# Conditioning modulation in a streaming-encoder layer: the first four parts as column-tiled matmuls on TensorE

## The chip, the cores and the metric

The kernel runs on one core of a Trainium2 chip. The metric is the device time of one execution in microseconds. The time before is the median of three runs. One more execution was profiled; all rows of the trace below come from it.

## The reference

One post-norm layer on a sequence of 256 tokens with width 2048, in float32. A conditioning vector c gives six modulation vectors of 2048 columns each:

```
mod = silu(c) @ w_mod + b_mod                 # w_mod is 2048 x 12288, 100 MB
sh1, sc1, gt1, sh2, sc2, gt2 = split(mod, 6)
h = x * (1 + sc1) + sh1
proj = h @ w_in                               # 2048 x 5956, four mixers read it
mix = concat(rwkv7, sparse attention, chunk attention, retention) @ w_out
x = layer_norm(alpha * x + (1 + gt1) * mix)
h = x * (1 + sc2) + sh2
x = layer_norm(alpha * x + (1 + gt2) * (silu(dwconv(h @ w_gate)) * (h @ w_up)) @ w_down)
```

Nothing of the layer can start before sh1 and sc1, because h is the operand of every column of w_in.

## The kernel before

**The large products.** A weight is streamed from memory once, in chunks of 512 KB (128 partitions x 1024 float32) through a ring of four buffers (RAW). Each chunk n is split into a high and a low part: ScalarE writes WHI (`split_hi`, L500), VectorE writes WLO = RAW - WHI (`split_lo`, L787). h and later operands are split the same way (HHI, HLO). TensorE then makes three matmuls for each product: high by high, low by high, high by low. A w_in chunk is 24 matmuls with 256 moving columns. The SP queue loads chunk n when the split of chunk n-4 is done; ScalarE may overwrite WHI when TensorE has used chunk n-4.

**The modulation.** It is made in 12 parts of 1024 columns. A part is 16 weight rows of 512 KB: row t holds, for each of the 128 partitions p, the 1024 columns of weight line 16p + t. The pool queue loads the rows into a ring of four (MODR, L434 for the first four parts); row q waits for `mod_done` to say that row q-3 is consumed. VectorE consumes them: `mod_add` (L803, L806) multiplies row t by column t of CC (= silu(c), one value per partition) and adds it to ACC, in float32, 16 times per part. What is left is a sum over the 128 partitions, which TensorE makes in `mod_reduce`: eight matmuls with 128 columns of ACC as the stationary operand and a column of ones as the moving one, into eight columns of the bank M[3] (each shows as two passes in the trace). VectorE adds b_mod there (`mod_cols`, L814) and so has the values per column of h.

**The order at the start.** The first four parts are arranged so that part g holds 512 columns of sh1 and 512 of sc1: with it, four of the 16 tiles of h can be made. So there are four groups. After part g, VectorE makes h tiles 4g to 4g+3 (L846), ScalarE their high part (L524), VectorE their low part (L836), and TensorE can run the seven w_in chunks 7g to 7g+6 (`chunk_at`, GROUP_CHUNKS = 7), which accumulate the key, receptance, value and low-rank columns over the h tiles of that group. Meanwhile VectorE sums the 16 rows of part g+1 between its splits, in a fixed order: rows 0 and 1 beside h, then two rows and one split by turns. TensorE's own order is: the transposes of the parameter rows (PROW, L1406) and of x (L1413), then for n = 0 to 27 the reduction of part n/7 when n is a multiple of 7 (`first_parts`), and the two halves of chunk n (`w_in_half`). Parts 4 to 9 are summed on VectorE later, beside the rest of the w_in chunks and the mixers; two more beside the up product. The SP queue's first w_in load waits until ten rows are consumed.

**Banks.** TensorE writes eight PSUM banks, G[0..3] and M[0..3]. The first 28 chunks accumulate in all G banks and M[0] to M[2]; M[3] is free for the modulation.

Lines that the prediction's steps touch: L434 (row loads), L376 to L389 (SP loads), L500, L524, L516 (copies of the transposed x), L787, L803, L806, L814, L836, L846, L1373 (the helper `mm`, under whose line nearly all matmuls are recorded), L1406, L1413.

Of the kernel before, what the change touches and what calls it, by code (L numbers as in the profile page):

```python
# [11 lines left out]
D, T, P = 2048, 256, 128  # L12
KT = D // P
# [15 lines left out]
RING = 4  # L29
AHEAD = 3  # L30
# [39 lines left out]
GROUPS = 4  # L70
GROUP_CHUNKS = 7
FIRST_CHUNKS = (GROUPS - 1) * GROUP_CHUNKS
MODS_BESIDE_H = 2
# [91 lines left out]
def encoder_layer(nc, x, c, w_mod, b_mod, w_in, rwkv_mu, rwkv_w0, rwkv_w2, rwkv_a0, rwkv_a2, rwkv_g2,  # L165
# [7 lines left out]
    def sb(name, shape, off_kb, dt=f32):  # L173
        return nc.alloc_sbuf_tensor_at(name, shape, dt, offset=base + int(off_kb * 1024))
# [26 lines left out]
    KKN, TA = sb("KKN", [P, T], 150), sb("TA", [P, T], 151)  # L201
    CU, EP = sb("CU", [P, 2, 129], 152), sb("EP", [P, 2, 129], 153.0625)
    LT, DI, DT = sb("LT", [P, 4, P], 154.25), sb("DI", [P, 4, P], 156.25), sb("DT", [P, 4, P], 158.25)
    XI, ET = sb("XI", [P, 4, P], 160.25), sb("ET", [P, 4, P], 162.25)
    GTR, FTR = sb("GTR", [P, 4, P], 154.25), sb("FTR", [P, 4, P], 156.25)
    VTA = sb("VTA", [P, 2, GW], 164.25)
# [38 lines left out]
    def bc(ap, shape):  # L245

        return ap.unsqueeze(len(shape) - 1).broadcast_to(shape)
# [7 lines left out]
    S1, S2, RS = SM[:, 120:136], SM[:, 136:152], SM[:, 152:168]  # L255
    W4, T8, CSG, EPS = SM[:, 168:176], SM[:, 176:184], SM[:, 184:200], SM[:, 200:203]
    CCOL, CC4 = SM[:, 204:220], SM[:, 184:188]
    BST, MV = SM[:, 56:104], SM[:, 104:112]
    SCG, SHB, CONV = SM[:, 120:136], SM[:, 136:152], SM[:, 152:168]

    with ExitStack() as ctx:
        def sem(name):
            return ctx.enter_context(nc.semaphore(name))
# [31 lines left out]
        f_hi, f_lo = sem("f_hi"), sem("f_lo")  # L295
        out_ready, out_sent, scaled = [sem("out_ready0"), sem("out_ready1")], sem("out_sent"), sem("scaled")
        dve_own, zeroed, evac_lora = sem("dve_own"), sem("zeroed"), sem("evac_lora")


        EV = []  # L300
# [185 lines left out]
        def _(act):  # L486
# [27 lines left out]
            for r in range(8):  # L514
                act.wait_ge(xt_pe, r + 1)
                act.activation(XT[:, 2 * r:2 * r + 2, :], G[r % 4][:, :], ACT.Copy).then_inc(xt_act, 1)  # L516
            for n in range(AHEAD):
                split_hi(n)
            for kt in range(KT):
                if kt and kt % 4 == 0:  # L520
                    for n in range((kt // 4 - 1) * GROUP_CHUNKS, kt // 4 * GROUP_CHUNKS):
                        split_hi(n + AHEAD)
                act.wait_ge(h_new, kt + 1)
                act.activation(HHI[:, kt, :], HTMP[:, kt % 4, :], ACT.Copy).then_inc(h_hi, 1)  # L524

# [238 lines left out]
        def _(dve):  # L764
# [30 lines left out]
            def mod_add(m, t):  # L795

                q = m * KT + t
                dve.wait_ge(mod_in[t % RING], 16 * (q // RING + 1))
                a, w, ck = ACC[:, m % 2, :], MODR[:, t % RING, :], CC[:, t:t + 1]
                if t == 0:  # L800
                    if m >= 2:
                        dve.wait_ge(mod_sum, m - 1)
                    ins = dve.tensor_scalar(a, w, ck, None, ALU.mult)  # L803
                else:
                    dve.wait_ge(mod_done, q)
                    ins = dve.scalar_tensor_tensor(a, w, ck, a, ALU.mult, ALU.add)  # L806
                ins.then_inc(mod_done, 1)
# [15 lines left out]
            dve.wait_ge(c_in, 16)  # L823
            mark(dve.tensor_tensor(CC, CCOL, CSG, ALU.mult))
            settle()
            for t in range(KT):
                mod_add(0, t)
            dve.wait_ge(pcol_done, 3)
            mark(dve.tensor_scalar(OMU, PCOL[:, 0:14], -1.0, 1.0, ALU.mult, ALU.add))
            mark(dve.tensor_scalar(BMC[:, SC1:SH2], BMC[:, SC1:SH2], 1.0, None, ALU.add))  # L830
# [16 lines left out]
                                  MC[:, SH1 + kt:SH1 + kt + 1], ALU.mult, ALU.add).then_inc(h_new, 1)  # L847

            for g in range(GROUPS):
                mod_add(g + 1, 0)  # L850
                mod_cols(g)
                dve.wait_ge(mod_col, g + 1)
                for kt in (4 * g, 4 * g + 1):
                    h_new_tile(kt)
                for kt in (4 * g, 4 * g + 1):
                    h_split(kt, 0)
                for kt in (4 * g + 2, 4 * g + 3):
                    h_new_tile(kt)
                mod_add(g + 1, 1)
                for kt in (4 * g + 2, 4 * g + 3):  # L860
                    h_split(kt, 0)
                if g == 0:
                    for n in range(AHEAD):
                        split_lo(n)
                if g < GROUPS - 1:
                    for t in range(MODS_BESIDE_H, KT):
                        mod_add(g + 1, t)
                        if t % 2:
                            split_lo(g * GROUP_CHUNKS + t // 2 - 1 + AHEAD)

            def evac_in(b):

# [498 lines left out]
        def _(pe):  # L1371
# [23 lines left out]
            def mod_reduce(m, acc=ACC, at=0):  # L1395

                for q in range(8):
                    ins = mm(M[3][:, at + q:at + q + 1], acc[:, m % 2, q * P:(q + 1) * P], ONES[:, 0:1],
                             start=True, stop=True)
                ins.then_inc(mod_sum, 1)  # L1400
# [3 lines left out]
            pe.wait_ge(prow_in, 16 * 13)  # L1404
            for g, n in enumerate((122, 120, 96)):
                pe.transpose(M[g][:, 0:n], PROW[0:n, g, :], IDENT[0:n, 0:n]).then_inc(pcol_pe, 1)  # L1406
            pe.wait_ge(x_in, 32)
            for r in range(8):
                if r >= 4:
                    pe.wait_ge(xt_act, r - 3)  # L1410
                for q in range(4):
                    kt, t = 2 * r + q // 2, q % 2
                    ins = pe.transpose(G[r % 4][:, q * P:(q + 1) * P], X0[:, t, kt * P:(kt + 1) * P], IDENT)  # L1413
                ins.then_inc(xt_pe, 1)

            def first_parts(ms):
                for m in ms:
                    pe.wait_ge(mod_done, (m + 1) * KT)
                    if m:
                        pe.wait_ge(mod_col, m)  # L1420
                    mod_reduce(m)

            def w_in_half(n, half):

# [233 lines left out]
            turns = mod_turns()  # L1658
            for n in range(N0_OUT):
                if n <= FIRST_CHUNKS and n % GROUP_CHUNKS == 0:  # L1660
                    first_parts((n // GROUP_CHUNKS,))
                for half in range(2):
                    w_in_half(n, half)
                    if (n, half) in turns:
                        m = turns[n, half]
                        if n >= RW_TO:
                            pe.wait_ge(rw_act, UNITS * len(RW_ACT))
                        pe.wait_ge(mod_done, (m + 1) * KT)
                        pe.wait_ge(mod_col, m)
                        mod_reduce(m)  # L1670
                    u, stage = rw_stage(n, half)
                    kind, a = mix_step(n, half)
                    if (n, half) in SETUP:
                        setup(SETUP[n, half])
                    elif stage:
                        rwkv(u, stage)
                    elif kind == "indexer":
                        indexer(2 * a)
                        indexer(2 * a + 1)
                    elif kind == "attention":  # L1680
                        attention(*divmod(a, HEADS + 2))
                    elif kind == "retention":
                        retention(a)
                    elif kind == "norm":
                        norm_d(a)
                if n == RW_TO:
                    gate_a()
# [153 lines left out]
```

## Time and profile before

| | |
|---|---|
| median of three runs | 1508.18 us (1495.85 to 1513.52) |
| the profiled execution | 1511.2 us, span of its instructions 1509.4 us |
| TensorE matmuls (PE) | 1371.2 us busy, 91% of the span |
| TensorE weight loads (PEld) | 1264.5 us, 84% |
| VectorE (DVE) | 1026.0 us, 68% |
| ScalarE (ACT) | 557.7 us, 37% |
| GpSimd (POOL) | 150.0 us, 10% |
| DMA | 319.07 MB, mean 211 GB/s |
| mean granted TensorE clock | 0.943 of 2.4 GHz |

The engines run their own instruction streams in order and meet at semaphores. A busy share is an average over the whole span, and the stages of this kernel have different limits, so the rows further down are cut to stretches. Matmuls are pipelined: the duration of one contains the filling and emptying of the array, and the time that it costs its successor is the distance between two starts. A float32 matmul whose operands are not split shows as two passes.

### The profile page before, as it was taken

The numbers are of one execution on the slowest core, as the hardware profiler recorded it, in microseconds if no ns is written. First come the engines' busy times: TensorE is split into PE (matmuls) and PEld (weight loads), VectorE is DVE, ScalarE is ACT, GpSimd is POOL, SyncE is SP. The second block draws the span as 40 slices with busy tenths as digits, with TensorE's granted clock in tenths as the row PEclk, the third lists the DMA queues.
The fourth block names the chain that finished last, engine by engine and source line by source line (L and its number), as shares of the span: only waits on it lengthen the run. The fifth ranks groups of instructions, "written<-read, shape, count | busy, mean of one in ns | idle before, by whom it ended". The sixth has DMA issues, their size and how long they took to land.

```text
span 1509.4 us, 23866 instructions
## 1 busy us (share of the span) xinstructions
PE 1371.2 (91%) x9247; PEld 1264.5 (84%) x9247; DVE 1026.0 (68%) x1320; ACT 557.7 (37%) x771; POOL 150.0 (10%) x221
## 2 busy tenths in 40 slices
PE   1676689999999999997799999999999999999994
PEld 1666689999988767786799999999999998888883
DVE  4877797677788987556977776655556555545545
ACT  2222351213323443433344443444444444333331
POOL 3233110100010110100600000000000000000001
PEclk8778789699999999898899999999999999999997
DMA  9999885555465774755278776565565565766561
GB/s 321 326 326 325 312 274 163 178 169 180 155 195 173 259 236 150 298 181 154 87 266 303 251 263 209 165 184 156 178 196 181 179 188 189 247 198 194 182 204 60
DMA packets 142822, 319.07 MB, mean 211 GB/s; under 512 B 12110, under 2 KB 19616, under 8 KB 141728
## 3 DMA queue, kind: packets, MB, share of 16 engines
q1 hardware_dynamic: 114528, 213.23, 43.8%
q0 software_dynamic: 28224, 104.87, 20.4%
q8 instruction: 48, 0.79, 0.2%
q14 instruction: 22, 0.18, 0.0%
HBM read 315.97 MB, written 2.10 MB: 211 GB/s over the span
## 4 chain that ended last, share of the span: by engine, by line
PE 49%; DVE 2%; issue 0%; DVEq 0%
PE G L1373 49%; PE M L1373 0%; DVE X L1357 0%; DVE X L1366 0%; DVE X L1364 0%; DVE SM L1285 0%; DVE WLO L792 0%; DVE HLO L836 0%; DVE X L1340 0%; DVE SM L1342 0%; DVE ZT L1338 0%; DVE SM L1281 0%; DVE SM L1226 0%; DVE ACC L1276 0%; DVE SM L1361 0%
## 5 line engine op out<-in xcount | busy, mean ns | idle before, releaser
L1373 PE MATMUL G<-HHI,WHI 128*128 128x256 f32 x1856 | 543.3, 293 | 20.7 <-DVE WLO L787 9.1
L1373 PE MATMUL G<-HLO,WHI 128*128 128x256 f32 x1856 | 533.9, 288 | 0.0
L1373 PE MATMUL G<-HHI,WLO 128*128 128x256 f32 x1856 | 533.4, 287 | 0.0
L1373 PEld LDWEIGHTS G<-HHI,WHI 128*128 128x128 f32 x1856 | 365.6, 197 | 25.7 <-issue 18.8
L787 DVE TENSOR_TENSOR WLO<-RAW,WHI 128x1024 fp32r<-128x1024 f32 x210 | 256.4, 1227 | 167.9 <-ACT WHI L500 165.7
L1373 PEld LDWEIGHTS G<-HLO,WHI 128*128 128x128 f32 x1856 | 365.7, 197 | 0.6 <-issue 0.5
L1373 PEld LDWEIGHTS G<-HHI,WLO 128*128 128x128 f32 x1856 | 365.1, 197 | 0.0
L500 ACT ACTIVATE WHI<-RAW 128x1024 fp32r<-128x1024 f32 x210 | 221.7, 1060 | 362.9 <-PE G L1373 301.1
L792 DVE TENSOR_TENSOR WLO<-RAW,WHI 128x1024 fp32r<-128x1024 f32 x174 | 210.6, 1229 | 150.7 <-ACT WHI L506 150.7
L506 ACT ACTIVATE WHI<-RAW 128x1024 fp32r<-128x1024 f32 x174 | 180.0, 1054 | 198.8 <-PE G L1373 166.6
L806 DVE SCALAR_TENSOR_TENSOR ACC<-MODR,SM,ACC 128x1024 f32<-128x1024 f32 x150 | 191.9, 1279 | 31.3 <-DMA MODR<-in_w_mod_dram 28.1
L1373 PE MATMUL G<-WHI,FHI 128*128 128x512 f32 x352 | 136.9, 389 | 0.0
L1373 PE MATMUL G<-WLO,FHI 128*128 128x512 f32 x352 | 136.9, 389 | 0.0
L1373 PE MATMUL G<-WHI,FLO 128*128 128x512 f32 x352 | 136.9, 389 | 0.0
L1373 PE MATMUL G<-WHI,HHI 128*128 128x512 f32 (+1 forms) x256 | 102.3, 400 | 0.3 <-DVE WLO L787 0.3
L1373 PE MATMUL G<-WHI,HLO 128*128 128x512 f32 (+1 forms) x256 | 99.4, 388 | 0.0
L1373 PE MATMUL G<-WLO,HHI 128*128 128x512 f32 (+1 forms) x256 | 99.2, 388 | 0.0
L441 POOL DMA_DIRECT2D MODR<-in_w_mod_dram x96 | 51.0, 532 | 373.9 <-DVE ACC L806 348.6
L1373 PEld LDWEIGHTS G<-WHI,FLO 128*128 128x128 f32 x352 | 66.1, 188 | 13.8
L1373 PEld LDWEIGHTS G<-WHI,FHI 128*128 128x128 f32 x352 | 66.1, 188 | 13.8
L1373 PEld LDWEIGHTS G<-WLO,FHI 128*128 128x128 f32 x352 | 66.1, 188 | 13.5
L1373 PE MATMUL M<-CFT,ACC 128*128 128x1 f32 x192 | 31.3, 294 | 45.8 <-DVE ACC L806 44.3
(266 smaller groups left out, 1459.5 us busy)
## 6 DMA issues: line engine op xcount, KB each, us to landing
MODR<-in_w_mod_dram POOLq DMA_DIRECT2D x192, 512.0 KB, 5.8
RAW<-in_w_up_dram SPq DMA_DIRECT2D x176, 512.0 KB, 4.5
RAW<-in_w_in_dram SPq DMA_DIRECT2D x88, 512.0 KB, 5.4
RAW<-in_w_down_dram SPq DMA_DIRECT2D x88, 512.0 KB, 4.3
RAW<-in_w_out_dram SPq DMA_DIRECT2D x32, 512.0 KB, 4.2
X<-in_x_dram SPq DMA_DIRECT2D x2, 1024.0 KB, 9.4
XR<-in_x_dram POOLq DMA_DIRECT2D x2, 1024.0 KB, 6.7
out_dram<-X SPq DMA_DIRECT2D x4, 512.0 KB, 2.6
```

Source lines behind the costliest of these rows:

```text
L441: pool.dma_start(MODR[:, t % RING, :], wm[:, t, ds(m * MOD_W, MOD_W)])\
L500: act.activation(WHI[:, s, :, :], RAW[:, s, :, :], ACT.Copy).then_inc(hi_done, 1)
L506: act.activation(WHI[:, s, :, :], RAW[:, s, :, :], ACT.Copy).then_inc(hi_done, 1)
L787: dve.tensor_tensor(WLO[:, s, :, :], RAW[:, s, :, :], WHI[:, s, :, :].bitcast(f32), ALU.subtract).then_inc(lo_done, 1)
L792: dve.tensor_tensor(WLO[:, s, :, :], RAW[:, s, :, :], WHI[:, s, :, :].bitcast(f32), ALU.subtract).then_inc(lo_done, 1)
L806: ins = dve.scalar_tensor_tensor(a, w, ck, a, ALU.mult, ALU.add)
L1373: return pe.matmul(out_, l, r, start=start, stop=stop, skip_group_check=True)
```

## The change

The weight rows of the first four parts are no longer multiplied on VectorE. TensorE takes row t as the moving operand, in two halves of 512 columns, and as the stationary operand CW[:, t, :], which is column t of silu(c) repeated 32 times. The product sums over the 128 partitions at once and leaves 32 equal lines. Row t's half s writes lines 64 (t mod 2) + 32 s to + 32 of bank M[3], that is, one of four column quarters of the array, and accumulates over the eight rows of the same parity. After 16 rows ScalarE copies the bank to ROWS (`mod_rows`), and `group_reduce` makes the eight columns with ROWS as the stationary operand and SELC, a column with ones at two lines, as the moving one, which adds the two parities and turns lines to columns in one step.

TensorE's program issues the 16 rows of part 0 behind the PROW transposes, with the eight steps of x's transposes between rows 4 to 11, and those of part g+1 behind the 14 half chunks of group g: one row behind each, two behind the seventh and the last. `mod_done` for these rows is now counted by TensorE. VectorE makes CW and SELC once, and in groups 0 to 2 is left with the h tiles and splits. Part 4 and all later ones are summed on VectorE as before.

```diff
@@ -201,6 +201,7 @@
     KKN, TA = sb("KKN", [P, T], 150), sb("TA", [P, T], 151)
     CU, EP = sb("CU", [P, 2, 129], 152), sb("EP", [P, 2, 129], 153.0625)
     LT, DI, DT = sb("LT", [P, 4, P], 154.25), sb("DI", [P, 4, P], 156.25), sb("DT", [P, 4, P], 158.25)
+    CW, ROWS = sb("CW", [P, KT, 32], 158.25), sb("ROWS", [P, 512], 160.25)
     XI, ET = sb("XI", [P, 4, P], 160.25), sb("ET", [P, 4, P], 162.25)
     GTR, FTR = sb("GTR", [P, 4, P], 154.25), sb("FTR", [P, 4, P], 156.25)
     VTA = sb("VTA", [P, 2, GW], 164.25)
@@ -255,6 +256,7 @@
     S1, S2, RS = SM[:, 120:136], SM[:, 136:152], SM[:, 152:168]
     W4, T8, CSG, EPS = SM[:, 168:176], SM[:, 176:184], SM[:, 184:200], SM[:, 200:203]
     CCOL, CC4 = SM[:, 204:220], SM[:, 184:188]
+    SELC = SM[:, 220:222]
     BST, MV = SM[:, 56:104], SM[:, 104:112]
     SCG, SHB, CONV = SM[:, 120:136], SM[:, 136:152], SM[:, 152:168]
 
@@ -295,6 +297,7 @@
         f_hi, f_lo = sem("f_hi"), sem("f_lo")
         out_ready, out_sent, scaled = [sem("out_ready0"), sem("out_ready1")], sem("out_sent"), sem("scaled")
         dve_own, zeroed, evac_lora = sem("dve_own"), sem("zeroed"), sem("evac_lora")
+        c_wide, rows_act = sem("c_wide"), sem("rows_act")
 
 
         EV = []
@@ -514,12 +517,20 @@
             for r in range(8):
                 act.wait_ge(xt_pe, r + 1)
                 act.activation(XT[:, 2 * r:2 * r + 2, :], G[r % 4][:, :], ACT.Copy).then_inc(xt_act, 1)
-            for n in range(AHEAD):
+            def mod_rows(g):
+
+                act.wait_ge(mod_done, (g + 1) * KT)
+                act.activation(ROWS[:, :], M[3][:, :], ACT.Copy).then_inc(rows_act, 1)
+
+            for n in range(AHEAD - 1):
                 split_hi(n)
+            mod_rows(0)
+            split_hi(AHEAD - 1)
             for kt in range(KT):
                 if kt and kt % 4 == 0:
                     for n in range((kt // 4 - 1) * GROUP_CHUNKS, kt // 4 * GROUP_CHUNKS):
                         split_hi(n + AHEAD)
+                    mod_rows(kt // 4)
                 act.wait_ge(h_new, kt + 1)
                 act.activation(HHI[:, kt, :], HTMP[:, kt % 4, :], ACT.Copy).then_inc(h_hi, 1)
 
@@ -798,8 +809,8 @@
                 dve.wait_ge(mod_in[t % RING], 16 * (q // RING + 1))
                 a, w, ck = ACC[:, m % 2, :], MODR[:, t % RING, :], CC[:, t:t + 1]
                 if t == 0:
-                    if m >= 2:
-                        dve.wait_ge(mod_sum, m - 1)
+                    dve.wait_ge(mod_done, q)
+                    dve.wait_ge(mod_sum, m - 1)
                     ins = dve.tensor_scalar(a, w, ck, None, ALU.mult)
                 else:
                     dve.wait_ge(mod_done, q)
@@ -823,8 +834,9 @@
             dve.wait_ge(c_in, 16)
             mark(dve.tensor_tensor(CC, CCOL, CSG, ALU.mult))
             settle()
-            for t in range(KT):
-                mod_add(0, t)
+            dve.wait_ge(cf_in, 16)
+            dve.tensor_tensor(SELC, IDENT[:, 0:64:32], IDENT[:, 64:128:32], ALU.add).then_inc(c_wide, 1)
+            dve.tensor_copy(CW[:, :, :], bc(CC, (P, KT, 32))).then_inc(c_wide, 1)
             dve.wait_ge(pcol_done, 3)
             mark(dve.tensor_scalar(OMU, PCOL[:, 0:14], -1.0, 1.0, ALU.mult, ALU.add))
             mark(dve.tensor_scalar(BMC[:, SC1:SH2], BMC[:, SC1:SH2], 1.0, None, ALU.add))
@@ -847,7 +859,8 @@
                                   MC[:, SH1 + kt:SH1 + kt + 1], ALU.mult, ALU.add).then_inc(h_new, 1)
 
             for g in range(GROUPS):
-                mod_add(g + 1, 0)
+                if g == GROUPS - 1:
+                    mod_add(GROUPS, 0)
                 mod_cols(g)
                 dve.wait_ge(mod_col, g + 1)
                 for kt in (4 * g, 4 * g + 1):
@@ -856,17 +869,16 @@
                     h_split(kt, 0)
                 for kt in (4 * g + 2, 4 * g + 3):
                     h_new_tile(kt)
-                mod_add(g + 1, 1)
+                if g == GROUPS - 1:
+                    mod_add(GROUPS, 1)
                 for kt in (4 * g + 2, 4 * g + 3):
                     h_split(kt, 0)
                 if g == 0:
                     for n in range(AHEAD):
                         split_lo(n)
                 if g < GROUPS - 1:
-                    for t in range(MODS_BESIDE_H, KT):
-                        mod_add(g + 1, t)
-                        if t % 2:
-                            split_lo(g * GROUP_CHUNKS + t // 2 - 1 + AHEAD)
+                    for i in range(GROUP_CHUNKS):
+                        split_lo(g * GROUP_CHUNKS + i + AHEAD)
 
             def evac_in(b):
 
@@ -1404,8 +1416,9 @@
             pe.wait_ge(prow_in, 16 * 13)
             for g, n in enumerate((122, 120, 96)):
                 pe.transpose(M[g][:, 0:n], PROW[0:n, g, :], IDENT[0:n, 0:n]).then_inc(pcol_pe, 1)
-            pe.wait_ge(x_in, 32)
-            for r in range(8):
+
+            def x_tiles(r):
+                pe.wait_ge(x_in, 32)
                 if r >= 4:
                     pe.wait_ge(xt_act, r - 3)
                 for q in range(4):
@@ -1413,12 +1426,30 @@
                     ins = pe.transpose(G[r % 4][:, q * P:(q + 1) * P], X0[:, t, kt * P:(kt + 1) * P], IDENT)
                 ins.then_inc(xt_pe, 1)
 
-            def first_parts(ms):
-                for m in ms:
-                    pe.wait_ge(mod_done, (m + 1) * KT)
-                    if m:
-                        pe.wait_ge(mod_col, m)
-                    mod_reduce(m)
+            def mod_row(g, t):
+
+                if t == 0 and g:
+                    pe.wait_ge(mod_col, g)
+                q = g * KT + t
+                pe.wait_ge(mod_in[t % RING], 16 * (q // RING + 1))
+                for s in range(2):
+                    p0 = 64 * (t % 2) + 32 * s
+                    ins = mm(M[3][p0:p0 + 32, :], CW[:, t, :], MODR[:, t % RING, s * 512:(s + 1) * 512],
+                             start=t < 2, stop=t >= KT - 2)
+                ins.then_inc(mod_done, 1)
+
+            def group_reduce(g):
+                pe.wait_ge(rows_act, g + 1)
+                for q in range(8):
+                    ins = mm(M[3][:, q:q + 1], ROWS[:, q % 4 * P:(q % 4 + 1) * P], SELC[:, q // 4:q // 4 + 1],
+                             start=True, stop=True)
+                ins.then_inc(mod_sum, 1)
+
+            pe.wait_ge(c_wide, 2)
+            for t in range(KT):
+                mod_row(0, t)
+                if 4 <= t < 12:
+                    x_tiles(t - 4)
 
             def w_in_half(n, half):
 
@@ -1658,9 +1689,13 @@
             turns = mod_turns()
             for n in range(N0_OUT):
                 if n <= FIRST_CHUNKS and n % GROUP_CHUNKS == 0:
-                    first_parts((n // GROUP_CHUNKS,))
+                    group_reduce(n // GROUP_CHUNKS)
                 for half in range(2):
                     w_in_half(n, half)
+                    if n < FIRST_CHUNKS:
+                        g, i = divmod(2 * n + half, 2 * GROUP_CHUNKS)
+                        for t in range(KT * i // (2 * GROUP_CHUNKS), KT * (i + 1) // (2 * GROUP_CHUNKS)):
+                            mod_row(g + 1, t)
                     if (n, half) in turns:
                         m = turns[n, half]
                         if n >= RW_TO:
```

## Rows read from the trace of the kernel before

**Rows 1.** The page, busy tenths of TensorE in 40 equal slices

```profile
PE   1676689999999999997799999999999999999994
```

**Rows 2.** Windows of groups 0 to 2: length, engines' busy us, granted clock, DMA

```profile
51.52:88.34 36.82, 25.96 (x184) 25.70 (x185) 30.17 (x30) 7.11 (x8) 10.86 (x15) 0.78 0.98 354
88.34:126.29 37.95, 26.52 (x184) 26.07 (x185) 30.16 (x33) 8.80 (x11) 11.58 (x16) 0.81 0.89 316
126.29:165.70 39.41, 26.09 (x185) 25.83 (x185) 30.34 (x33) 8.80 (x11) 10.68 (x16) 0.76 0.95 337
```

**Rows 3.** Waits 51.52 to 165.70: us, times, longest

```profile
POOL MODR L434 <- DVE ACC L806: 65.2, 39, 4.8
...
PE M L1373 <- DVE ACC L806: 28.4, 3, 11.3
...
DVE ACC L806 <- DMA MODR<-in_w_mod_dram: 15.9, 13, 4.2
```

**Rows 4.** Timeline of TensorE, first turn: start, duration, instruction, idle before

```profile
73.63 0.28 PE L1373 MATMUL M<-HHI,WLO 128*128 128x256 f32 x1
82.73 3.58 PE L1373 MATMUL M<-CFT,ACC 128*128 128x1 f32 x16 [8.82 <-DVE ACC L806]
88.34 0.55 PE L1373 MATMUL G<-HHI,WHI 128*128 128x256 f32 x1 [2.04 <-DVE HLO L836]
```

**Rows 5.** Groups by form, VectorE, 51.52 to 165.70: busy us, mean ns, idle before

```profile
L806 DVE SCALAR_TENSOR_TENSOR ACC<-MODR,SM,ACC 128x1024 f32<-128x1024 f32 x44 | 56.4, 1282 | 17.4 <-DMA MODR<-in_w_mod_dram 15.9 <-DVE ACC L806 0.5
```

**Rows 6.** Timeline of TensorE, first matmuls of chunks 0, 1 and 2

```profile
51.52 0.58 PE L1373 MATMUL G<-HHI,WHI 128*128 128x256 f32 x1 [5.60 <-DVE WLO L787]
...
56.47 0.28 PE L1373 MATMUL G<-HHI,WHI 128*128 128x256 f32 x1
...
59.35 0.28 PE L1373 MATMUL M<-HHI,WHI 128*128 128x256 f32 x1
```

**Rows 7.** Timeline of TensorE, the gate matmuls

```profile
621.30 3.59 PE L1373 MATMUL M<-DGM,CFT 128*128 128x512 f32 x8
```

**Rows 8.** Timeline of TensorE, matmuls on 64 array rows, two heads

```profile
225.19 0.67 PE L1373 MATMUL M<-AR,BH 64*128 64x256 f32 x2 [1.36 <-DVE AR L950]
...
225.92 0.70 PE L1373 MATMUL M<-AR,BH 64*128 64x256 f32 x4
...
226.69 0.59 PE L1373 MATMUL M<-AR,BH 64*128 64x256 f32 x2
```

**Rows 9.** Timeline of TensorE, 64 array rows (MST,AR) and full array in turn

```profile
275.90 0.43 PE L1373 MATMUL M<-MST,AR 64*128 64x64 f32 x2
276.27 0.43 PE L1373 MATMUL M<-VTA,GTR 128*128 128x64 f32 x2
276.51 0.36 PE L1373 MATMUL G<-HHI,WHI 128*128 128x256 f32 x1
```

**Rows 10.** Timeline, a like copy and a like reduction

```profile
21.34 0.60 ACT L516 ACTIVATE XT<-G 128x512 f32<-128x512 f32 x1 [0.60 <-PE G L1413]
...
233.38 1.84 PE L1373 MATMUL M<-CFT,ACC 128*128 128x1 f32 x16
```

**Rows 11.** Timeline of the first part, all engines

```profile
12.04 0.72 POOL L434 DMA_DIRECT2D MODR<-in_w_mod_dram  x1 [7.54 <-DVE ACC L803]
...
18.76 1.28 DVE L806 SCALAR_TENSOR_TENSOR ACC<-MODR,SM,ACC 128x1024 f32<-128x1024 f32 x1 [0.33 <-DMA MODR<-in_w_mod_dram]
...
19.66 0.80 PE L1406 MATMUL M<-CFT,PROW 122*128 122x122 f32 x3 [19.66 <-DMA PROW<-in_b_mod_dram]
...
20.35 0.72 POOL L434 DMA_DIRECT2D MODR<-in_w_mod_dram  x1 [0.89 <-DVE ACC L806]
...
26.29 4.06 DVE L806 SCALAR_TENSOR_TENSOR ACC<-MODR,SM,ACC 128x1024 f32<-128x1024 f32 x3 [0.90 <-DMA MODR<-in_w_mod_dram]
...
42.34 3.58 PE L1373 MATMUL M<-CFT,ACC 128*128 128x1 f32 x16 [15.96 <-DVE ACC L806]
```

**Rows 12.** Window from 278 to 300, columns as in rows 2

```profile
278.00:300.00 22.00, 22.00 (x97) 20.91 (x97) 11.91 (x26) 5.45 (x21) 2.12 (x4) 0.50 0.62 196
```

## The prediction, made before the change was run

> **What bounds the kernel now.** The page's row of TensorE in 40 slices of 37.7 us comes first [rows 1]: it is 90% busy or more in nearly every slice from the seventh on, but only 10 to 80% in the first six. The change works inside the first five, so only the length of that stretch matters here: whatever is gained or lost before it ends moves the dense part behind it.
>
> Next, the windows cut at the moments when TensorE starts the w_in chunks 0, 7, 14 and 21, that is, group by group [rows 2]. The three groups took 36.82, 37.95 and 39.41 us, 114.18 us together. In each the DMA share is 0.89 to 0.98 and VectorE is busy about 30 us; TensorE is busy for only 26. So DMA and VectorE share the pace and TensorE has slack. The waits of the same stretch say where the slack lies [rows 3]: TensorE waited 28.4 us in three waits for the last sum into ACC, the pool queue waited 65.2 us for the sums to free its ring, and the sums themselves waited 15.9 us for their rows to land. The timeline shows one such turn [rows 4]: the last chunk's last matmul starts at 73.63, the reduction starts at 82.73 and takes 3.58 us, and the next chunk starts at 88.34.
>
> **What it removes.** Of the 64 row sums, 48 fall into these three groups [rows 5] (44 of one form at 1.28 us, the others are the first of a part): about 20 us of VectorE per group. It is left with some 10 of its 30 us and cannot pace it. TensorE's wait of about 9.5 us per group (28.4/3) goes with it. What is late next is TensorE itself, because the sums go there, in order, between its own matmuls.
>
> **What it adds to TensorE, per group.**
>
> Its chunks. A chunk is 24 matmuls; from 56.47 to 59.35 one took 2.88 us, while the first after a turn, 51.52 to 56.47, took 4.95 us [rows 6]; the granted clock, 0.78 over that group [rows 2], has its low part here. Seven chunks: 4.95 + 6 × 2.88 = 22.2; with the small stops seen (73.63 + 0.24 − 51.52 = 22.4) I take 22.4 us.
>
> Its rows. A weight row is two float32 matmuls of 512 columns. The nearest row is the gate matmul with a 512-column float32 operand: four of them are eight passes in 3.59 us, (3.59 − 0.59)/7 = 0.428 us per pass, two passes each [rows 7]. One row is four passes, 1.71 us one after the other. The two matmuls go to different column quarters of the array, and no row shows that. The nearest that does show two parts of the array is the head pair of the RWKV stage, where matmuls alternate between the upper and lower 64 array rows [rows 8]: one head's pair of blocks alone lasts from 225.19 to 225.92, 0.73 us, and the next stretch, with twice the instructions (four and four), lasts from 225.92 to 226.69, 0.77 us. Twice the work in the same time: the halves ran together. I take the same for quarters: 0.86 us per row, 16 rows 13.8 us. The ends are 0.86 and 1.71.
>
> The Trainium skill ("TensorE: Matmul & The Clock Gate", Measured speedup vs the span model) gives 2.38 times for three column tiles, not three; by that, an estimate, a row would take 1.08 us and a group 3.5 us more. No row here shows column tiles.
>
> The changes of shape. A pair of passes on 64 array rows, then full-array ones: from 275.90 to 276.27 is 0.37 us, against 0.24 from 276.27 to 276.51 where no shape changes behind the pair [rows 9]. So 0.12 us per change. Rows sit behind 14 half chunks, two changes each: 28 × 0.12 = 3.4 us. Ends: nothing and twice that.
>
> The Trainium skill ("TensorEngine Tiling (Array Packing)", Key Properties) says that changing the tiling mode drains the engine, which speaks against strewing rows between full-array matmuls; the 0.12 us agrees with it for row tiles.
>
> The turn. From the last row to the next chunk: ScalarE copies the row bank, 0.60 us as the like copy [rows 10], with two hand-overs 0.8; eight reducing matmuls, the same number as now, 1.84 us at full clock [rows 10] or 3.58 at half [rows 4]; then the columns, h and its split as now, 88.34 − 86.31 = 2.0 us. Together 4.6 to 6.4, I take 5.5. The copy is new on the path; the wait of ScalarE for the rows has only the HHI copies behind it, which cannot start earlier anyway.
>
> Sum: 22.4 + 13.8 + 3.4 + 5.5 = 45.1 us per group, 135.3 for three against 114.2: **+21 us**. The transfers of a group are 23 pieces of 0.524 MB, 12.1 MB, or 34 us at the 354 GB/s of the first window [rows 2]; they hide. The pool queue now waits for TensorE's rows, one per 2.6 us with four in the ring, about 10 us of cover against some 5 to 6 us from issue to use [rows 11] (the issue at 20.35 serves the sum at 26.29); I cost it at nothing, and up to 2 us a group if that cover fails.
>
> **The first group.** TensorE waits for the small parameter rows (PROW) until 19.66 [rows 11] before anything else in its program, and by then VectorE has begun its fifth row (18.76). So row 0 starts later and the ring of four stands full meanwhile. PROW itself may come earlier, since the rows that the pool queue issued from 12.04 on no longer compete with it; the fifth alone is 0.524 MB, and for 1 MB the gain is 3 us at the rate found below: 16.7 to 19.7. Then transposes 0.8, rows 0 and 1 at the low clock 1.7, pool issue 0.72, landing 3 to 5.2 (the upper as for the issue at 20.35; the lower an estimate, twice the 1.5 us that 0.524 MB take at that rate): row 4 is there at 22.9 to 28.1, 4 to 9 us later. From there transfers set the pace as now (16 pieces, 8.4 MB, from 18.76 to the reduction at 42.34 is 356 GB/s), so nothing is caught up. In the turn behind it VectorE no longer has a sum between h and the first splits (1.28 us [rows 5]), and the reduction may run warm: 0.5 to 2.3 back. Net +2 to +9, I take **+5**. The constants and the two wide copies that VectorE makes are ready before PROW. The 32 transposes of x move between rows 4 to 11, 0.2 us each, beside the transfers.
>
> Behind chunk 21 nothing changes: part 4's sums on VectorE, pool's later loads and the SP queue run as before, shifted.
>
> Total +26 us on the profiled execution's 1511.2, 1537; the median of the runs shown is 3 us lower, so I say **1534 us**. The forecast's own range: at the low end no cost of changing shape, short turns and +2 (40.8 per group, +10, 1518); at the high end twice the cost of changing shape, long turns and +9 (49.4 per group, +43, 1551).
>
> **Rivals.**
> *The quarters run one after the other.* 1.71 us per row: 58.8 per group, +62; the first group then hangs on TensorE (27 of rows, 6 of transposes, some 7 of changes and low clock behind 19) and ends about 16 later. 1511 + 78 − 3 = 1586. For: only row parts are seen to overlap, and they write different banks, these the same. Against: two independent parts of one array overlapped to the full. 14%.
> *Only the last pass of one overlaps the first of the other*, three pass times, 1.28 us: 51.8 per group, +41, +8 at the start: 1557. 10%.
> *The rows fit into TensorE's slack* (not slower). The place is the half chunk; it decides at (38.06 − 22.4 − 4.6)/16 = 0.69 us per row with its changes, against my 1.07. If a narrow pass streamed a column per cycle (0.43 per row), groups of 37.3 at most and 34 at least, where the transfers bound them, give −2 to −12, with +3: 1499 to 1509, I say 1506. For: 28.4 us of waiting. Against: the pass length is that of the moving columns, and nothing in it depends on the stationary width. 13%.
> *The clock.* From 278 to 300 TensorE was busy 22.00 us of 22 at the granted 0.50 [rows 12], so a busy engine can stay at 1.2 GHz. If rows and chunks did: 2 × (20.2 + 13.8) + 3.4 + 6.4 = 78 per group, 1636. 3%.
> The forecast keeps 60%.
>
> **The numbers.** One per cent, 15 us, is what a measurement of this kernel can tell from no change. Slower by more (over 1523): both overlap rivals, the clock, and four fifths of the forecast, with a little for the spread of runs: 0.73. Within: most of the slack rival and the low end of the forecast: 0.22. Faster: the transfer-bound corner, 0.05. The range 1505 to 1562 holds the forecast, the partial overlap and most of the slack rival.
>
> **What would show it.** The two matmuls of a row start together and the row takes 0.86 us; TensorE no longer waits for sums but is nearly full between turns; groups of 45 us; the DMA share falls to about 0.75; chunk 0 starts at about 56.5 and chunk 21 at about 192. Chunk 21 at or before 166 would make the prediction wrong, as would rows that start one after the other.

## The result, and the profile after

The changed kernel takes **1534.73 us** (median of four runs, 1527.98 to 1538.90) against 1508.47 us for the kernel before (four runs). The ratio is 1.0176, 95% interval 1.0111 to 1.0241: slower by 26 us. The profiled execution has a span of 1535.4 us, 26.0 more than the 1509.4 of before.

The page's slices of TensorE [rows 1] and of VectorE after. One slice is 38.4 us:

```profile
PE   4799889999999999999689999999999999999994
...
DVE  0222298758777887655987787655555555545545
```

TensorE now has 7 to 9 tenths in the second to fifth slices, and VectorE has 0 to 2 in the first five, where the sums stood. The early stretch is longer all the same. The windows of groups 0 to 2, from chunk 0 to 7, 14 and 21, columns as in [rows 2]:

```profile
56.91:100.79 43.88, 41.09 (x249) 26.45 (x249) 12.52 (x15) 7.67 (x9) 11.55 (x16) 0.93 0.87 311
100.79:143.31 42.52, 39.74 (x248) 25.92 (x249) 11.64 (x17) 9.36 (x12) 11.55 (x16) 0.94 0.80 282
143.31:190.99 47.68, 42.21 (x248) 27.02 (x249) 12.41 (x18) 9.36 (x12) 11.37 (x17) 0.89 0.80 269
```

Groups of 43.88, 42.52 and 47.68 us, 134.1 us together against 114.18 [rows 2]. VectorE is busy for 12 us of a group instead of 30, TensorE for 40 to 42 instead of 26, and the DMA share fell from between 0.89 and 0.98 to between 0.80 and 0.87. In the waits of this stretch (who, for whom; us, times, longest), the sums are gone from the list [rows 3] and TensorE is the one waited for:

```profile
POOL MODR L437 <- PE M L1385: 91.3, 38, 11.5
DVE WLO L798 <- ACT WHI L503: 77.8, 20, 8.3
...
PE M L1385 <- DMA MODR<-in_w_mod_dram: 2.7, 1, 2.7
```

Where TensorE's time goes is read from starts in its timeline, behind the first chunk of group 0:

```profile
64.68 0.39 PE L1385 MATMUL G<-HHI,WHI 128*128 128x256 f32 x1
...
66.30 1.05 PE L1385 MATMUL M<-MODR,CW 128*32 128x512 f32 x4
67.28 0.38 PE L1385 MATMUL G<-HHI,WHI 128*128 128x256 f32 x1
...
68.91 1.05 PE L1385 MATMUL M<-MODR,CW 128*32 128x512 f32 x4
69.89 0.38 PE L1385 MATMUL M<-HHI,WHI 128*128 128x256 f32 x1
```

From one chunk's start (64.68) to the next (69.89) are 5.21 us, against 2.88 for a chunk alone [rows 6]. So a place with a row costs (5.21 − 2.88)/2 = 1.17 us. The row's four passes are one entry, "x4", that lasts 1.05 us with its filling and emptying. Of the 14 places of a group two hold two rows ("x8").

The turn [rows 4], at the end of group 0:

```profile
94.99 1.06 PE L1385 MATMUL M<-MODR,CW 128*32 128x512 f32 x8
96.80 1.95 PE L1385 MATMUL M<-SM,ROWS 128*128 128x1 f32 x16 [0.74 <-ACT ROWS L523]
100.79 0.55 PE L1385 MATMUL G<-HHI,WHI 128*128 128x256 f32 x1 [2.04 <-DVE HLO L848]
```

The last two rows, eight passes, start at 94.99; the reduction starts 1.81 us later and the next chunk 3.99 us after that. The eight passes last as long as four: 1.06 us.

The start of part 0 [rows 11]:

```profile
17.62 0.80 PE L1418 MATMUL M<-CFT,PROW 122*128 122x122 f32 x3 [17.62 <-DMA PROW<-in_b_mod_dram]
18.35 3.56 PE L1385 MATMUL M<-MODR,CW 128*32 128x512 f32 x16
24.56 1.42 PE L1385 MATMUL M<-MODR,CW 128*32 128x512 f32 x4 [2.65 <-DMA MODR<-in_w_mod_dram]
...
50.21 1.95 PE L1385 MATMUL M<-SM,ROWS 128*128 128x1 f32 x16 [0.70 <-ACT ROWS L523]
```

PROW lands at 17.62 instead of 19.66, TensorE takes the four rows that had been waiting in 3.56 us, and then waits for the fifth, which it begins at 24.56 where VectorE had begun it at 18.76. The reduction starts at 50.21 instead of 42.34, and chunk 0 at 56.91 instead of 51.52. One more stop falls into group 2, where the SP queue also loads five constants of the later stages:

```profile
168.03 1.52 PE L1385 MATMUL M<-MODR,CW 128*32 128x512 f32 x4 [2.68 <-DMA MODR<-in_w_mod_dram]
```

So the 26 us are 5.4 before chunk 0 and 19.9 in the three groups. From chunk 21 to the end are 1344.4 us, against 1343.7 before. In other executions this last stretch takes 1328 to 1332 us, whatever the early stretch does (last section), so a median is uncertain by some 10 us, and the early stretch is read from the traces.

### The profile page after: what moved, and what is told of

It is laid out like the page before. It is cut to its first block, busy times and chain, and to the rows that moved or that the text cites. A ratio compares the mean times of both kernels' runs of the same rounds, so it can differ in the third digit from the quotient of the medians.

```text
span 1535.4 us, 24263 instructions
## 1 busy us (share of the span) xinstructions
PE 1432.7 (93%) x9503; PEld 1266.1 (82%) x9503; DVE 950.4 (62%) x1258; ACT 560.1 (36%) x775; POOL 149.6 (10%) x221
## 4 chain that ended last, share of the span: by engine, by line
PE 48%; DVE 2%; issue 0%; DVEq 0%
PE G L1385 48%; PE M L1385 0%; DVE X L1369 0%; DVE X L1378 0%; DVE X L1376 0%; DVE SM L1297 0%; DVE WLO L803 0%; DVE HLO L848 0%; DVE X L1352 0%; DVE SM L1354 0%; DVE ZT L1350 0%; DVE SM L1293 0%; DVE SM L1238 0%; DVE ACC L1288 0%; DVE SM L1373 0%
## 5 line engine op out<-in xcount | busy, mean ns | idle before, releaser
L817 DVE SCALAR_TENSOR_TENSOR ACC<-MODR,SM,ACC 128x1024 f32<-128x1024 f32 x90 | 114.9, 1277 | 1.7
L1385 PE MATMUL M<-MODR,CW 128*32 128x512 f32 x256 | 65.0, 671 | 10.6 <-DMA MODR<-in_w_mod_dram 10.6
```

The source lines that it names most:

```text
L1385: return pe.matmul(out_, l, r, start=start, stop=stop, skip_group_check=True)
```

## The experiments

All times of chunks are starts in the timeline of TensorE of the profiled execution, in us. "Rest" is from chunk 21 to the end of the span. Medians and ratios are against the kernel before, run on the same chip in the same session.

```
                     chunk 0  groups 0, 1, 2        sum     chunk 21  rest
before                 51.5   36.8   38.0   39.4    114.2    165.7   1343.7
after                  56.9   43.9   42.5   47.7    134.1    191.0   1344.4
E1 pairs               57.1   43.9   47.3   43.8    134.9    192.0   1329.6
E2 early               50.0   43.8   44.1   48.4    136.2    186.2   1331.6
E3 both                50.0   44.3   44.7   45.7    134.7    184.7   1329.7
E4 one quarter         64.2   54.7   54.7   54.6    164.0    228.2   1346.3
E5 ring 8              59.0   43.1   43.6   44.0    130.7    189.7   1339.1
E6 ring 8, pairs       58.8   35.9   36.6   37.0    109.4    168.2   1331.0
E7 ring 8, pairs,early 52.4   36.3   35.3   38.2    109.8    162.2   1328.3
E8 E7 + zero matmuls   52.4   36.0   35.9   36.1    108.0    160.4   1348.6
E9 before + ring 8     51.2   33.2   33.0   32.9     99.1    150.3   1331.8
E10 E7 again           52.2   35.6   36.4   37.0    109.1    161.3   1330.7
```

The theory under test (A): TensorE's own series of chunks, rows, changes of shape and turn sets a group. The rival (B): the ring of four, which TensorE frees late, starves the transfers, and they set it.

**E4, one quarter.** Both matmuls of a row go to one column quarter:

```diff
-p0 = 64 * (t % 2) + 32 * s
+p0 = 32 * (t % 4)
-start=t < 2, stop=t >= KT - 2
+start=t < 4 and s == 0, stop=t >= KT - 4 and s == 1
```

> Both matmuls of a row go to the same column quarter (which holds the sum of the two halves, so sh1 and sc1 are wrong): the same passes, places and transfers, but no overlap inside a row. Theory A: a row behind a half chunk takes 1.72 instead of 0.86 us, 14 places, +12 us per group and 0 to 4 at the start: 1570 to 1576 us. Theory B: TensorE has slack, at most +5 us in all, 1535 to 1540 us.

1569.1 us, ratio 1.0407 (1.0329 to 1.0485): just below the forecast. The groups are 10.8, 12.2 and 6.9 us longer than in the changed kernel, whose third holds the stop at 168.03; for the first two the forecast of 12 holds. Chunk 0 starts 7.3 us later, where 0 to 4 were forecast. A row behind a half chunk and the next chunk's first matmul, in the timeline of TensorE:

```profile
81.21 1.90 PE L1385 MATMUL M<-MODR,CW 128*32 128x512 f32 x4
83.05 0.39 PE L1385 MATMUL M<-HHI,WHI 128*128 128x256 f32 x1
```

1.84 us from the row's start to the next chunk's, where the changed kernel needs 0.98 (66.30 to 67.28 above). The difference, 0.86, is two of the four passes at 0.43. So the two quarters of a row run at the same time in the changed kernel, and TensorE has no slack that would hide their running in turn.

**E1, pairs.** The rows stand in pairs behind whole chunks:

```diff
-if n < FIRST_CHUNKS:
-    g, i = divmod(2 * n + half, 2 * GROUP_CHUNKS)
-    for t in range(KT * i // (2 * GROUP_CHUNKS), KT * (i + 1) // (2 * GROUP_CHUNKS)):
+if n < FIRST_CHUNKS and half == 1:
+    g, i = divmod(n, GROUP_CHUNKS)
+    for t in range(2 * (8 * i // GROUP_CHUNKS), 2 * (8 * (i + 1) // GROUP_CHUNKS)):
```

> Rows of a part are put in pairs behind whole chunks: seven places per group instead of fourteen, two rows at a place (four at the last). Theory A (TensorE's own series sets the group: chunks 22.4, 0.86 us per pass group of up to four quarters, 0.30 per place for the changes of shape, turn 4.75): 22.4 + 8 x 0.86 + 7 x 0.30 + 4.75 = 36 us per group, held up by transfers to 36 to 39 instead of 42.5 to 47.7 now; 1508 to 1517 us. Theory B (the pool queue waits for TensorE's rows, so a ring of four and the transfers set the group): pairs free the ring in bursts, groups stay at 43 to 46, 1530 to 1540 us.

1526.6 us, ratio 1.0165 (1.0089 to 1.0240). The groups did not become shorter: 43.9, 47.3, 43.8. In the timeline of group 0 (entries with rows, then the turn):

```profile
66.64 1.06 PE L1385 MATMUL M<-MODR,CW 128*32 128x512 f32 x8
...
70.69 1.84 PE L1385 MATMUL M<-MODR,CW 128*32 128x512 f32 x8
...
89.45 1.85 PE L1385 MATMUL M<-MODR,CW 128*32 128x512 f32 x8
92.29 1.05 PE L1385 MATMUL M<-MODR,CW 128*32 128x512 f32 x4 [0.99 <-DMA MODR<-in_w_mod_dram]
94.28 1.05 PE L1385 MATMUL M<-MODR,CW 128*32 128x512 f32 x4 [0.94 <-DMA MODR<-in_w_mod_dram]
96.02 2.85 PE L1385 MATMUL M<-SM,ROWS 128*128 128x1 f32 x16 [0.70 <-ACT ROWS L523]
100.91 0.55 PE L1385 MATMUL G<-HHI,WHI 128*128 128x256 f32 x1 [2.04 <-DVE HLO L848]
```

The second pair, at 66.64, takes 1.06 us for eight passes: two rows cost TensorE what one does. But others stretch to 1.84 and 1.85, because the second row of the pair comes late, and the last two rows of the part come one by one, each behind its transfer, until 94.28. The waits of the three groups add up to this (TensorE's weight loads are the first instruction of a row, so they carry it):

```profile
PEld M L1385 <- DMA MODR<-in_w_mod_dram: 22.5, 19, 3.6
```

The ring hands over a row only when one of four is free, so TensorE's series became shorter and the rows' arrival took its place at once. Theory A's number for this kernel was wrong; theory B's 43 to 46 us holds for two of the three groups, and the median lies between the two forecasts.

**E5, ring of eight**, the other arrangement as in the changed kernel. Four more row buffers lie where the first mixer's columns come later (the semaphores of the rows, which follow, are left out here):

```diff
+MODX = sb("MODX", [P, RING, MOD_W], 104)
+def row_at(q):
+    return (MODR if q % 8 < RING else MODX)[:, q % RING, :]
...
-if q >= RING:
-    pool.wait_ge(mod_done, q - RING + 1)
+if q >= 2 * RING:
+    pool.wait_ge(mod_done, q - 2 * RING + 1)
...
```

> As the changed kernel, but the rows of the first four parts go through a ring of eight buffers instead of four. Theory A (with one row behind each half chunk TensorE's own series sets the group, the ring only its few stops): three groups together 126 to 130 us instead of 134.1, chunk 21 at 182 to 187, 1515 to 1530 us. Theory B (the ring of four is the limit already): three groups 114 to 122 us, chunk 21 at 171 to 179.

1525.6 us, ratio 1.0123 (1.0073 to 1.0173). Windows of the three groups:

```profile
59.00:102.10 43.10, 40.28 (x248) 25.99 (x249) 12.54 (x15) 7.67 (x9) 11.57 (x16) 0.94 0.91 307
102.10:145.80 43.70, 40.90 (x249) 26.27 (x249) 11.71 (x17) 9.36 (x12) 11.57 (x16) 0.93 0.80 286
145.80:189.70 43.90, 41.13 (x248) 26.47 (x249) 12.33 (x18) 9.36 (x12) 8.49 (x13) 0.93 0.72 242
```

43.1, 43.7 and 43.9 us: theory A's case, just above its upper end. The stop of group 2 is gone, which is the whole gain of 3.4 us. Chunk 0 starts 2.1 us later (PROW lands at 20.67 instead of 17.62, with eight rows and not four issued at the start), so chunk 21 at 189.7 is only 1.3 us earlier, and later than the 182 to 187 forecast. In the groups TensorE is busy for 40 to 41 of 43 to 44 us, and the DMA share falls to 0.72. With one row per half chunk TensorE sets the group, not the ring.

**E6, pairs and the ring of eight.**

> Pairs behind whole chunks and the ring of eight. Theory A (pairs alone gained nothing because the ring of four then was the next limit, 43 to 47 us a group, close under TensorE's): groups of 36 to 39 us, three together 108 to 117, chunk 21 at 166 to 174, 1498 to 1518 us. If the transfers themselves or the waits between chunks were what held the pairs: 128 to 135 us together, as before.

1501.0 us, ratio 1.0004 (0.9968 to 1.0041):

```profile
58.80:94.70 35.90, 33.12 (x249) 25.60 (x249) 12.53 (x15) 7.68 (x9) 11.55 (x16) 0.93 0.95 340
94.70:131.20 36.50, 33.76 (x248) 25.99 (x248) 11.57 (x17) 9.36 (x12) 11.55 (x16) 0.92 0.92 335
131.20:168.20 37.00, 33.19 (x248) 25.36 (x249) 12.34 (x18) 9.37 (x12) 8.49 (x13) 0.92 0.90 312
```

36 to 37 us per group, as forecast from TensorE's series (36), and 25 us off the sum. The first pair of group 0:

```profile
63.65 1.06 PE L1390 MATMUL M<-MODR,CW 128*32 128x512 f32 x8
```

Its eight passes take 1.06 us; the rows are there when TensorE comes to them. E1, E5 and E6 together: either step alone gains 3.4 us at most, both gain 25. The two limits lay one under the other.

**E2, the early start.** The PROW transposes move behind row 5:

```diff
-pe.wait_ge(prow_in, 16 * 13)
-for g, n in enumerate((122, 120, 96)):
-    pe.transpose(M[g][:, 0:n], PROW[0:n, g, :], IDENT[0:n, 0:n]).then_inc(pcol_pe, 1)
...
 for t in range(KT):
     mod_row(0, t)
-    if 4 <= t < 12:
-        x_tiles(t - 4)
+    if t == 5:
+        pe.wait_ge(prow_in, 16 * 13)
+        for g, n in enumerate((122, 120, 96)):
+            pe.transpose(M[g][:, 0:n], PROW[0:n, g, :], IDENT[0:n, 0:n]).then_inc(pcol_pe, 1)
+    if 6 <= t < 14:
+        x_tiles(t - 6)
```

> Part 0 starts before the parameter rows are there: their three transposes move behind row 5, the transposes of x to rows 6 to 13. Theory A: row 4 is summed at about 19 instead of 24.6, chunk 0 starts at 48 to 50 instead of 56.9, nothing after it changes: 1526 to 1529 us. Theory B for the first group (its transfers set it, the late start is made up): chunk 0 at 55 or later, 1533 to 1536 us.

1519.8 us, ratio 1.0130 (1.0037 to 1.0223). Part 0 in the timeline:

```profile
10.67 1.92 PE L1385 MATMUL M<-MODR,CW 128*32 128x512 f32 x4 [10.67 <-DMA MODR<-in_w_mod_dram]
13.63 5.83 PE L1385 MATMUL M<-MODR,CW 128*32 128x512 f32 x16 [1.04 <-DMA MODR<-in_w_mod_dram]
...
20.93 0.51 PE L1451 MATMUL M<-CFT,PROW 122*128 122x122 f32 x3
...
41.95 1.95 PE L1385 MATMUL M<-SM,ROWS 128*128 128x1 f32 x16 [0.70 <-ACT ROWS L523]
50.01 0.58 PE L1385 MATMUL G<-HHI,WHI 128*128 128x256 f32 x1 [6.11 <-DVE WLO L798]
```

Rows start at 10.67 as on VectorE before, PROW is transposed at 20.93, chunk 0 starts at 50.0: 6.9 us earlier than in the changed kernel and 1.5 earlier than before. The cause of the first group's loss is so shown: TensorE's order, which put a wait for small transfers ahead of the first row. 4.8 us of it are left at chunk 21. The median is 15 us below that of the changed kernel, and below the 1526 to 1529 forecast; what goes beyond the 4.8 us lies behind chunk 21, where this profile has 1331.6 us and not 1344.4.

**E3, pairs and early.**

> Pairs and the early start together. Theory A: the two gains add, about 7 + 22: chunk 21 at 155 to 165, 1500 to 1510 us, level with the kernel before or a little faster. Theory B: at most the smaller of them, 1525 or more.

1528.8 us, ratio 1.0180 (1.0112 to 1.0248). Chunk 21 at 184.7: the early start's gain alone, since the pairs have none without the ring. The forecast of 1500 to 1510 failed as E1's did, and theory B's 1525 or more holds.

**E7, pairs, ring of eight and early.**

> Pairs, ring of eight and the early start. Theory A: chunk 0 at 47 to 50, three groups 108 to 117 us, chunk 21 at 157 to 166, so level with the kernel before (165.7) or up to 8 us ahead: 1490 to 1508 us. If the ring was not the limit: chunk 21 at 178 to 185, as with pairs and early start alone.

1495.2 us, ratio 0.9966 (0.9929 to 1.0003). Chunk 0 starts at 52.4, later than the 47 to 50 forecast. The groups take 109.8 us together, and chunk 21 starts at 162.2, 3.5 us ahead of the kernel before: level, as forecast.

**E8, zero matmuls in the turn**, added to E7. ZER is a tile of zeros that VectorE makes at the start.

```diff
+if g:
+    for q in range(4):
+        mm(G[0][:, 0:256], ZER[:, :], CFT[:, 0:256])
...
```

> As the one before, with four float32 matmuls of a zero stationary (they add nothing) behind the reductions of groups 1 to 3, where TensorE waits 2 us for h. If the short stop of a turn is what lowers the clock of the next chunks: the first chunk after a turn takes 3 to 3.5 us instead of about 5, 2 us per group less where TensorE is the limit, chunk 21 at 152 to 160. If it is not the stop, or the transfers bind: no difference to the one before.

1503.8 us, ratio 0.9988 (0.9942 to 1.0033). The timeline of the turn behind group 0:

```profile
84.40 1.95 PE L1392 MATMUL M<-SM,ROWS 128*128 128x1 f32 x16 [0.74 <-ACT ROWS L529]
86.21 2.51 PE L1392 MATMUL G<-CFT,ZER 128*128 128x256 f32 x8
88.39 0.55 PE L1392 MATMUL G<-HHI,WHI 128*128 128x256 f32 x1
```

The stop is filled, from 86.21 until the chunk starts, but the clock did not stay up: the granted clock is 0.80 while the zeros run and 0.70 in the chunk behind them, and 0.54 and 0.90 at the next turn. Up to its pair of rows chunk 7 takes 4.15 us (88.39 to 92.54) and chunk 14 takes 3.48, against 4.29 and 5.28 in E7 and 5.38 and 4.44 in E10, which is E7 once more. One of the two lies in the 3 to 3.5 us forecast. The groups are 1.1 to 1.8 us shorter in sum, while E7 and E10 differ by up to 1.2 in single groups. So the zeros did not keep the clock at full level, and whether they help at all is not shown; other data were not tried.

**E9, the kernel before with the ring of eight.** The same edit of the ring, with the sums on VectorE.

> The kernel before (sums on VectorE) with the ring of eight. Theory A (before, VectorE's 30 us, its stops for rows that had not landed and the turn made the 38 us): groups of 34.5 to 36.5 us, three together 103 to 110 instead of 114.2, chunk 21 at 154 to 162, 1495 to 1503 us: as much as the ring gave the changed kernel's paired form, so what made that form level was the ring and not TensorE. Rival (the stops were the transfers' own rate, not the ring): 112 to 116 together, no difference to the kernel before.

1483.3 us, ratio 0.9898 (0.9855 to 0.9941): it beats the kernel before and the changed one. The windows of the groups:

```profile
51.20:84.40 33.20, 26.07 (x185) 25.81 (x185) 29.98 (x30) 7.10 (x8) 10.86 (x15) 0.81 1.01 365
84.40:117.30 32.90, 26.46 (x184) 26.17 (x184) 30.11 (x33) 8.80 (x11) 11.58 (x16) 0.81 1.00 365
117.30:150.30 33.00, 25.52 (x185) 25.29 (x185) 30.30 (x33) 8.79 (x11) 7.77 (x12) 0.81 0.99 349
```

Groups of 33 us, and the DMA share is 1.00. The sums, by form (busy us, mean ns, idle before):

```profile
L815 DVE SCALAR_TENSOR_TENSOR ACC<-MODX,SM,ACC 128x1024 f32<-128x1024 f32 x24 | 30.7, 1281 | 1.7 <-DVE ACC L815 0.5
...
L815 DVE SCALAR_TENSOR_TENSOR ACC<-MODR,SM,ACC 128x1024 f32<-128x1024 f32 x20 | 25.6, 1281 | 0.9
```

The idle time before a sum was 17.4 us in this stretch [rows 5] and is 2.6 now, and TensorE waits in the first turn 5.09 us instead of 8.82 [rows 4]:

```profile
78.78 3.58 PE L1382 MATMUL M<-CFT,ACC 128*128 128x1 f32 x16 [5.09 <-DVE ACC L815]
84.39 0.55 PE L1382 MATMUL G<-HHI,WHI 128*128 128x256 f32 x1 [2.04 <-DVE HLO L845]
```

So the rows' late landings before were the ring's, not the transfers' own rate. What sets the 33 us now is read from VectorE's timeline, from one turn to the next:

```profile
82.39 0.17 DVE L823 TENSOR_TENSOR MC<-M,BMC 128x8 f32<-128x8 f32 x1 [1.87 <-PE M L1382]
...
115.33 0.17 DVE L823 TENSOR_TENSOR MC<-M,BMC 128x8 f32<-128x8 f32 x1 [1.86 <-PE M L1382]
```

From 82.39 to 115.33 are 32.94 us. VectorE is busy for 30.1 of a group, and the only stops that the timeline shows between these two entries are 0.16 us for ScalarE and 1.86 us for the reduction: no sum waits for a row there. So VectorE's own series sets the group, and the transfers, at a DMA share of 1.00, just keep up with it. The gain was larger than expected, 15 us instead of 4 to 11.

**E10, E7 again**, beside E9 on the same chip.

> Pairs, ring of eight and early start once more, beside the one before on the same chip. Theory A: three groups 108 to 111 us, chunk 21 at 160 to 164, 0 to 1 per cent faster than the kernel before and within 1 per cent of the kernel before with the ring of eight. If VectorE's sums were the costly part: clearly faster than that one, by 8 us or more.

1495.6 us, ratio 0.9989 (0.9954 to 1.0023), chunk 21 at 161.3: level with the kernel before, and 11 us behind E9 there, as theory A allows. With the same ring, a group takes 33 us with the sums in VectorE's series and 36.4 with the rows in TensorE's: the second series is the longer one.

## Why the prediction was right

The time, 1534.7 against 1534 forecast, and the way were right, and by the steps named:

- **TensorE becomes the bound.** E4 and E5 show it: doubling a row's time moves the groups by it, while doubling the ring takes away only the stop in group 2.
- **The row, 0.86 us by overlap of column quarters.** Shown by E4. The estimate of 1.08 us that the prediction sets beside it was not borne out. The overlap goes further than I took: where two rows are there, behind two of the places and in E6's pairs, four quarters run in the time of one (eight passes in 1.06 us). So a group pays 14 times, not 16.
- **The change of shape.** I took 0.24 us per place from row parts; 1.17 − 0.86 = 0.31 was measured. The two misses, 16 × 1.07 = 17.2 forecast and 14 × 1.17 = 16.4 measured, nearly cancel, which is luck.
- **The turn.** 5.5 forecast; from the last row's passes (94.99 + 0.86) to the chunk 4.9 measured. The reduction ran in 1.95 us, at full clock.
- **The first group.** +5 forecast, +5.4 measured; PROW at 17.62 and row 4 at 24.56 lie inside the stated bounds, and E2 takes the loss away. On the way the reduction came 7.9 us later than before, 2.1 more than row 4 did, which the sum did not hold, and the turn behind it, 6.70 us instead of 9.18, gave 2.5 back, just above the 0.5 to 2.3 forecast.
- **The pool queue's ring, costed at nothing or up to 2 us a group.** E5: 3.4 us over three groups, which is the one stop. Without it the three groups are 130.7 us against 135.3 forecast, so the sum was some 1.5 us per group too high, and the stop, which it held at nothing, brought the total close: luck again.
- Three groups 134.1 against 135.3; chunk 0 at 56.9 against 56.5, chunk 21 at 191.0 against 192; nothing behind it.

What was not right: "DMA and VectorE share the pace" of the kernel before. The DMA share of 0.89 to 0.98 looked like a limit near at hand. E9 shows that the same transfers fit into 33 us, that VectorE's own series is as long as that, and that the 5 us more of the groups before were waits for rows that the ring of four made (15.9 us in three groups [rows 3]). It did not touch the sum, since the groups before were taken as measured; but it hid the better change. The DMA share of about 0.75 that I gave as a sign was also too low: 0.80 to 0.87.

The rivals. The quarters in turn are told apart: E4 builds that case (1569 where I had worked out 1586, its groups 54.7 us and not 58.8, its chunk 0 12.7 us later than before and not 16). E4 and E5 leave no slack for the rows to fit into. The partial overlap is excluded by the starts: a row is 0.86 shorter than in E4, where its four passes take 1.72, so 0.86 and not 1.28. The clock did not stay low: the granted clock of the three groups is 0.93, 0.94 and 0.89.

## What to carry to other kernels

An engine with idle time in a stage is not free for any work in it: here 9.5 us of waiting per group stood against 14 places of 1.17 us, 16.4 in all. Add up the engine's series, with the new work in its order, first. Where an engine waits for transfers and the transfers' share is below 1, make the ring deeper before anything is moved to another engine; here that alone gave 1%, and moving the sums cost 1.8%. A small transfer that one engine must wait for ahead of a stream holds the whole stream, so its place in the order counts as much as its size.

## What the hardware showed

**A long stretch at the low clock, in some executions.** About 110 us after chunk 21 the changed kernel's profile has 28 us at a granted clock of 0.51 of 2.4 GHz, the lower of its two levels, with TensorE busy all the time; E6's profile at the same place of the program has 1.00 (windows; the row ahead of each is the stretch from chunk 21):

```profile
191.00:301.00 110.00, 101.51 (x750) 98.29 (x750) 97.00 (x145) 43.39 (x86) 15.86 (x30) 0.90 0.68 228
301.00:329.00 28.00, 28.00 (x126) 26.77 (x126) 14.61 (x33) 6.92 (x26) 2.64 (x5) 0.51 0.55 171
```

```profile
168.00:278.00 110.00, 100.67 (x748) 97.20 (x748) 96.78 (x146) 43.41 (x86) 15.92 (x30) 0.90 0.70 231
278.00:306.00 28.00, 27.27 (x227) 26.43 (x227) 21.69 (x41) 8.15 (x28) 3.71 (x7) 1.00 0.73 232
```

In 28 us TensorE made 126 matmuls there and 227 here, after as much work in the 110 us before (750 and 748). The kernel before shows it too [rows 12]. The profiles of before, after, E4 and E8 have it, with 1343.7 to 1348.6 us from chunk 21 to the end; E1, E3, E6, E7, E9 and E10 have none and E2 a dip of a few us, with 1328.3 to 1331.8; E5 has a short one and 1339.1. What starts it was not found; it came in kernels of either kind.

**Column quarters.** Two float32 matmuls with a 32-column stationary and 512 moving columns, on two quarters, take 0.86 us, as one does (E4: 1.72 for the two on one quarter); four of them on four quarters take the same (the eight passes of 1.06 us at 94.99), into one bank. Standing between full-array matmuls a row costs 0.31 us more (1.17 − 0.86).
